# Decoder layer on 8 cores: v of tiles 2 and 3 moved, other PSUM banks, a split tanh and two store queues at the end

### What is the reference?

```python
h = rms_norm(x, norm_pre)                                   # x: 2048 + 64 rows of 1024
u, v, g_sg, x_lru, g_lru = jnp.split(h @ w_in, [...], axis=-1)
z = rms_norm(v.reshape(B, T, SG_HEADS, SG_HEAD_DIM), sg_norm)
y_sg = u * chunk_spatial_mix(z, sg_w, sg_b) * jax.nn.silu(g_sg)
...                                                         # y_lru: conv, gates, recurrence
g_a, g_b = jnp.split(jax.nn.sigmoid(h @ w_merge + b_merge), 2, axis=-1)
merged = g_a * (y_sg @ w_branch_sg) + g_b * (y_lru @ w_branch_lru)
x = x + rms_norm(merged @ w_out, norm_post)
x = x + jax.nn.sigmoid(x @ w_ple_gate + b_ple_gate) * (p_l @ w_ple)
```

### What does the change do?

In the first stage v of tile 2 is done before the transposition of tile 3, and v of tile 3 before that of tile 4, and ScalarE's order there follows. At the end tile 14 uses banks 2 to 5, tile 15 banks 6, 7, 0 and 1, tile 16 banks 2 to 4, with waits to match; the gate of tile 15 signals after each half, and its tanh is done in halves; two of the four last stores are issued by ScalarE's queue.

```diff
-        def bank_g(t): return 2 if t == 15 else 6
-        def bank_p(t): return 4 if t == NT - 1 else 0
+        def bank_g(t): return 2 if t == 14 or t == NT - 1 else 6
+        def bank_p(t): return 4 if t == 14 or t == NT - 1 else 0
...
             transposes(2)
-            for j in range(3, NSTEP):
+
+            for j in (3, 4):
+                v_half(0, j - 1)
+                transposes(j)
+            for j in range(5, NSTEP):
...
-                elif t <= NB:
+                elif t < 14:
                     te.wait_ge(dve_gb, t)
+                elif t == 14:
+                    te.wait_ge(dve_x1s, 16)
                 elif t == 15:
-                    te.wait_ge(dve_x1s, 16)
+                    te.wait_ge(dve_gb, 14)
                 else:
-                    te.wait_ge(act_tgt, 16)
+                    te.wait_ge(act_tgt, 15)
...
-                i.then_inc(pe_G, 1)
+                    if hf or t == 15:
+                        i.then_inc(pe_G, 1)
...
                 if t == NT - 1:
-                    te.wait_ge(dve_x1s, NT + 1)
+                    te.wait_ge(dve_gp, 2 * 14 + 1)
...
+                    elif t == 14:
+                        te.wait_ge(dve_x1s, NT + 1)
+                    elif t == 15:
+                        te.wait_ge(dve_gp, 2 * 13 + 1 + hf)
                     elif t:
                         te.wait_ge(dve_gp, 2 * t - 1 + hf)
...
             copy_hT(0)
             square_x(2)
-            for j in range(1, NSTEP):
+            square_x(3)
+            copy_hT(2)
+            square_x(4)
+            square_v(0, 0)
+            act(out=bsb[:].rearrange("p h t -> p (h t)"), in_=psA[:, 5, :], func=AF.Copy)._wait_ge(pe_nrm, 3).then_inc(act_nrm, 1)
+            square_v(0, 1)
+            for j in range(3, NSTEP):
                 if j + 2 < NT:
                     square_x(j + 2)
                 if j < NT and j % 2 == 0:
                     copy_hT(j)
-                if j == 2:
-                    act(out=bsb[:].rearrange("p h t -> p (h t)"), in_=psA[:, 5, :], func=AF.Copy)._wait_ge(pe_nrm, 3).then_inc(act_nrm, 1)
...
                 g2 = psA[0:n, bank_g(t):bank_g(t) + 2, :].rearrange("p a b -> p (a b)")
+                if t == 15:
+                    for hf in range(2):
+                        act(out=tgt(t)[:, hf * 512:(hf + 1) * 512], in_=g2[:, hf * 512:(hf + 1) * 512], func=AF.Tanh,
+                            scale=0.5)._wait_ge(pe_G, 16 + hf).then_inc(act_tgt, 1)
+                    return
...
+            for q in range(2):
+                se.wait_ge(dve_y, 2 * NT - 1 + q)
+                se.dma_start(out=yout[TPR:NTOK, 512 + q * 256:512 + (q + 1) * 256],
+                             in_=yv(NT - 1)[64:128, q * 256:(q + 1) * 256]).then_inc(d_y[(NT - 1) % 3], 16)
...
             for q in range(2):
                 sp.wait_ge(dve_y, 2 * NT - 1 + q)
-                for hf in range(2):
-                    c0 = hf * 512 + q * 256
-                    sp.dma_start(out=yout[TPR:NTOK, c0:c0 + 256],
-                                 in_=yv(NT - 1)[64 * hf:64 * hf + 64, q * 256:(q + 1) * 256]).then_inc(d_y[(NT - 1) % 3], 16)
+                sp.dma_start(out=yout[TPR:NTOK, q * 256:(q + 1) * 256],
+                             in_=yv(NT - 1)[0:64, q * 256:(q + 1) * 256]).then_inc(d_y[(NT - 1) % 3], 16)
```

More of the change, by code:

```diff
@@ L654, in gate @@
                         for hf in range(2):
-                            mm(psA[64 * hf:64 * hf + 64, 6 + q, 0:256], lhsT=ones_b[:, 0:64], rhs=bghi[:, hf * 512 + q * 256:hf * 512 + q * 256 + 256],
+                            mm(psA[64 * hf:64 * hf + 64, bank_g(t) + q, 0:256], lhsT=ones_b[:, 0:64], rhs=bghi[:, hf * 512 + q * 256:hf * 512 + q * 256 + 256],
                                start=True, stop=False, skip_group_check=True)
@@ L659, in gate @@
                                 s0 = 4 * hf + 2 * q
-                                i = mm(psA[64 * hf:64 * hf + 64, 6 + q, 0:256].rearrange("p (s t) -> p s t", t=128), lhsT=x1T(t)[:, k, 0:64],
+                                i = mm(psA[64 * hf:64 * hf + 64, bank_g(t) + q, 0:256].rearrange("p (s t) -> p s t", t=128), lhsT=x1T(t)[:, k, 0:64],
                                        rhs=wg[:, s0:s0 + 2, k, :], start=False, stop=(k == KC - 1), skip_group_check=True)
@@ L917, in scalar_engine @@
             for q in range(2):
-                act(out=tgt(16)[:, q * 256:(q + 1) * 256], in_=psA[:, 6 + q, 0:256], func=AF.Tanh, scale=0.5)._wait_ge(pe_G, NT + q).then_inc(act_tgt, 1)
+                act(out=tgt(16)[:, q * 256:(q + 1) * 256], in_=psA[:, bank_g(16) + q, 0:256], func=AF.Tanh, scale=0.5)._wait_ge(pe_G, NT + 1 + q).then_inc(act_tgt, 1)
+            for q in range(2):
+                se.wait_ge(dve_y, 2 * NT - 1 + q)
+                se.dma_start(out=yout[TPR:NTOK, 512 + q * 256:512 + (q + 1) * 256],
+                             in_=yv(NT - 1)[64:128, q * 256:(q + 1) * 256]).then_inc(d_y[(NT - 1) % 3], 16)
         def vector_engine():
@@ L1215, in out_gate @@
                 p = psA[:, bank_p(t), cs] if last else psA[:, bank_p(t) + part, :]
-                if part == 0 or last:
-                    ve.wait_ge(act_tgt, t + part + 1)
+                if t >= 15:
+                    ve.wait_ge(act_tgt, 16 + 2 * (t - 15) + part)
+                elif part == 0:
+                    ve.wait_ge(act_tgt, t + 1)
                 stt(out=tgt(t)[:, cs], in0=tgt(t)[:, cs], scalar=1.0, in1=p, op0=ALU.add,
```

### Where does the old version spend its time?

The page is one execution under the profiler, slowest core; times in us unless marked ns, Lnnn a source line. Parts: engine busy times, 40 slices in busy tenths (PEclk is TensorE's granted clock), DMA queues, the critical chain, the costliest instruction groups (busy, mean ns, idle before and its releaser), DMA issues.

```text
span 705.9 us, 10245 instructions; the slowest of 8 cores (703.8 to 705.9 us)
## 1 busy us (share of the span) xinstructions
PE 690.2 (98%) x3846; PEld 327.8 (46%) x3846; DVE 468.3 (66%) x614; ACT 340.0 (48%) x520; POOL 96.1 (14%) x164
## 2 busy tenths in 40 slices
PE   7899999999999999999999999999999999999996
PEld 3354444444554444445444444444444444444443
DVE  2789783889898988989982321413314167888886
ACT  3786436686868586686863112021020134343432
POOL 2469421010100101010111001000010000000000
PEclk9999999999999999999999999999999999999999
DMA  8975083040303123040347411321123495665563
GB/s 168 252 233 90 2 126 54 15 60 1 61 1 60 19 41 59 3 61 1 59 67 152 69 31 31 49 42 31 31 39 52 99 184 135 171 182 170 149 171 121
DMA packets 38842, 58.98 MB, mean 84 GB/s; under 512 B 20165, under 2 KB 20805, under 8 KB 38410
## 3 DMA queue, kind: packets, MB, share of 16 engines
q0 software_dynamic: 12240, 25.20, 23.2%
q1 hardware_dynamic: 26400, 33.05, 16.3%
q10 hardware_dynamic: 154, 0.07, 0.1%
HBM read 69.47 MB, written 9.72 MB: 112 GB/s over the span
## 4 chain that ended last, share of the span: by engine, by line
PE 92%; DMA 2%; DVE 2%; ACT 1%; issue 1%; POOL 1%; POOLq 0%; DVEq 0%; ACTq 0%; SPq 0%
PE psA L454 63%; PE psA L629 8%; PE psA L441 7%; PE psA L671 7%; PE psA L462 2%; PE psA L483 2%; DMA ring<-wst 2%; PE psA L693 2%; PE psA L473 1%; DMA ylru<-xin 1%; PE psA L427 1%; DVE ylru L1218 1%; DVE ylru L1222 0%; DVE ylru L944 0%; DVE ylru L1207 0%
## 5 line engine op out<-in xcount | busy, mean ns | idle before, releaser
L454 PE MATMUL psA<-hT,ring 128*128 128x512 bf16 x1536 | 338.1, 379 | 0.0
L454 PEld LDWEIGHTS psA<-hT,ring 128*128 128x128 bf16 x1536 | 148.6, 98 | 174.5 <-issue 0.4
L1265 POOL DMA_DIRECT2D ring<-wst x80 | 43.3, 551 | 394.6 <-PE psA L494 213.8
L1136 DVE SCALAR_TENSOR_TENSOR S<-S,psA 128x1024 f32<-128x1024 f32 x16 | 19.4, 1220 | 110.1 <-PE psA L454 110.1
L1051 DVE SCALAR_TENSOR_TENSOR mg<-mg,pv 128x1024 f32<-128x1024 f32 x48 | 61.6, 1284 | 20.4 <-ACT mg L771 19.5
L848 ACT ACTIVATE S<-psA,hb 128x1024 f32<-128x1024 f32 x16 | 17.8, 1115 | 118.3 <-PE psA L454 116.9
L1269 POOL TENSOR_TENSOR smalls<-smalls,nhalf 128x1 f32<-128x1 f32 (+1 forms) x67 | 47.2, 712 | 162.9 <-DVE smalls L1182 123.3
L441 PE MATMUL psA<-ring,hT 128*128 128x512 bf16 (+1 forms) x272 | 61.0, 385 | 0.9 <-DMA ring<-wst 0.4
L671 PE MATMUL psA<-hT,zy 128*128 128x512 bf16 x256 | 58.2, 379 | 0.0
L629 PE MATMUL psA<-ring,mg 128*128 128x512 bf16 x256 | 57.7, 379 | 0.1
L454 PE MATMUL psA<-zy,ring 128*128 128x512 bf16 x256 | 56.6, 379 | 0.0
(11 more groups left out here) (152 smaller groups left out, 818.1 us busy)
## 6 DMA issues: line engine op xcount, KB each, us to landing
ring<-wst POOLq DMA_DIRECT2D x80, 256.0 KB, 6.2
hT<-xin SPq DMA_DIRECT2D x16, 512.0 KB, 5.1
yout<-ylru SPq DMA_DIRECT2D x16, 512.0 KB, 3.5
ylru<-xin SPq DMA_DIRECT2D x10, 512.0 KB, 7.5
mg<-xin SPq DMA_DIRECT2D x6, 512.0 KB, 7.2
hT<-wpg POOLq DMA_DIRECT2D x2, 1024.0 KB, 17.1
S<-pin POOLq DMA_DIRECT2D x1, 1056.0 KB, 10.9
wab<-wabx POOLq DMA_DIRECT2D x1, 512.0 KB, 6.4
```

Source lines behind the costliest of these rows:

```text
L454: m = mm(psA[:, BANKS[key][h], :], lhsT=ring[:, i % NRING, k, :], rhs=src[:, k, c0:c0 + 512], start=(k == 0), stop=(k == KC - 1))
L1136: stt(out=ta(v), in0=ta(v), scalar=1.0, in1=pair(("bA", v)), op0=ALU.add, op1=ALU.mult)._wait_ge(pe_bA, v + 1).then_inc(dve_t1, 1)
L1265: ge.dma_start(out=ring[:, i % NRING].rearrange("p k n -> p (k n)"), in_=wst[i]).then_inc(d_o if i >= O0 else d_r[i % NRING], 16)
```

### How fast was the old version?

| | before |
|---|---|
| time, median of 3 runs | 707.55 us (707.49 to 708.14) |
| profiled execution, its own time | 706.99 us |
| its span on the slowest core (cores: 703.8 to 705.9) | 705.9 us |
| PE busy | 690.2 us (98%) |
| DVE / ACT / POOL busy | 468.3 (66%) / 340.0 (48%) / 96.1 us (14%) |
| chain that ended last | PE 92%, DMA 2%, DVE 2%, ACT 1% |
| mean granted TensorE clock of that core | 0.996 |

### Faster or slower?

About level: a run takes 0.23% less time than it did.

| | before | after |
|---|---|---|
| time, median of 16 runs each | 707.54 us | 705.83 us (703.74 to 707.10) |
| ratio to before, 95% interval | | 0.9977 (0.9969 to 0.9984) |
| profiled execution, its own time | 706.99 us | 706.52 us |
| its span on the slowest core (all cores) | 705.9 us (703.8 to 705.9) | 705.4 us (701.3 to 705.4) |
| granted TensorE clock of that core (all cores) | 0.996 (0.994 to 1.000) | 0.992 (0.992 to 1.000) |

The kernel became faster by 0.23%, about 1.6 us. The forecast was 3.7 us, and 705.83 us lies outside its range of 702.4 to 705.5 us.

The account below looks back on a forecast made before the run. TensorE was taken to bound the kernel, busy 98% of the span. Gains of 1.2 us at the start, 2.0 at the end and 0.5 for stores sum to 3.7 us: 707.55 to 703.9 us, range 702.4 to 705.5.

Parts of the forecast that it names:

- TensorE stands 2.59 us ahead of tile 3's transposition, and v of tile 2 can fill that: First stage: v of tile 2 put into TensorE's 2.59 us wait for VectorE's normalised x gains 1.2 us net.
- The risk of a low clock: First stage: new waits keep clock low, four more v groups take 3.35 instead of 1.89 us, 710.9 us; slower 0.03.
- The end: Last stage: other banks and tanh in halves end it about 2.0 us earlier; stores on two queues save about 0.5 us.
- It is kept, since nothing behind waits on a clock of its own: Behind the first stage: its 1.2 us net gain lasts to the kernel's end.

### Why was the prediction wrong?

**The main cause.** The change is two changes of opposite sign. Its last stage saves about 3.4 us: with the last stage's edits alone the kernel took 704.63 us against 708.07 us before, ratio 0.9947. Its first stage, forecast to gain 1.2 us, costs about 1.5 us: with the first stage's edits alone the ratio was 1.0021 (1.0011 to 1.0032). Together they measured 0.9977. What the slowest core loses comes mostly from new waits of TensorE, in which its clock falls to the lower of its two levels (1.2 instead of 2.4 GHz) on some cores, and stays there over v of tiles 2 and 3: on the slowest core after, the granted clock was 0.50 from 24 to 32 us. With extra products of the identity matrix, whose result nobody reads, put into the waits and all else as in the change, the clock was 1.00 on every core from 20 to 40 us and the ratio 0.9947, that of the last stage alone. (Each ratio is to the kernel before, run beside it. The products also fill the wait ahead of tile 2's transposition, which the old order has too; without that part it wasn't tried. In the old order, products in the waits brought next to nothing: 0.9945, against 0.9947 without them.)

A smaller part is the order itself. With the first stage's edits alone, the slowest core's span grew by 1.65 us (707.15 to 708.80, mean over the runs) and the average core's by 0.6 us (705.78 to 706.37). With the waits filled in both orders, the slowest cores of the two orders aren't told apart (703.50 us in the new one, 703.34 in the old), but the new order's average core is still 0.6 us longer (702.58 and 701.97). So holding the clock frees the slowest core; it does not make the new order better than the old one on any of these counts.

**"TensorE stands 2.59 us ahead of tile 3's transposition, and v of tile 2 can fill that": the step that failed.** The forecast took a net gain of 1.2 us from it. Three things were wrong.

First, the size. The 2.59 us was read on the slowest core alone. On cores 1, 2, 5, 6 and 7 of the same execution that wait was 1.49 or 1.50 us, on core 4 1.97 us, and core 0 had none. On the slowest core, core 3, x came late: the squaring of tile 3's x waited 2.03 us for its transfer.

Second, the transposition that was put behind v is what VectorE waits for. It feeds the copy of tile 3's hT, and VectorE's next normalisation stands behind that copy in its order. Two cores show it that kept the full clock and transposed tile 2 at nearly the same time, 20.68 us before and 20.64 us after. In each fence the rows are the transposition of tile 3, VectorE's copy, its next normalisation, the transposition of tile 5, v of tile 4, and v of tile 6. The timeline of core 5 before, then of core 7 after:

```profile
22.77 0.61 PE L427 MATMUL psA<-ident,ylru 128*128 128x128 bf16 x8 [1.49 <-DVE ylru L944]
...
23.42 0.69 DVE L950 COPY hT<-psA 128x1024 bf16<-128x1024 bf16 x1 [0.65 <-PE psA L427]
24.03 1.27 DVE L944 SCALAR_TENSOR_TENSOR ylru<-mg,smalls,ylru 128x1024 bf16<-128x1024 f32 x1
...
27.87 0.61 PE L427 MATMUL psA<-ident,ylru 128*128 128x128 bf16 x8
28.32 1.89 PE L441 MATMUL psA<-ring,hT 128*128 128x512 bf16 x8
...
33.60 1.89 PE L441 MATMUL psA<-ring,hT 128*128 128x512 bf16 x8 [0.24 <-ACT hT L730]
```

```profile
24.18 0.61 PE L427 MATMUL psA<-ident,ylru 128*128 128x128 bf16 x8
...
24.83 0.69 DVE L974 COPY hT<-psA 128x1024 bf16<-128x1024 bf16 x1 [0.55 <-PE psA L427]
25.43 1.27 DVE L968 SCALAR_TENSOR_TENSOR ylru<-mg,smalls,ylru 128x1024 bf16<-128x1024 f32 x1
...
28.96 0.61 PE L427 MATMUL psA<-ident,ylru 128*128 128x128 bf16 x8 [0.97 <-DVE ylru L968]
29.41 1.89 PE L441 MATMUL psA<-ring,hT 128*128 128x512 bf16 x8
...
34.34 1.89 PE L441 MATMUL psA<-ring,hT 128*128 128x512 bf16 x8
```

VectorE's copy and its next normalisation come 1.4 us later, and TensorE waits 0.97 us for VectorE ahead of tile 5. v of tile 4 starts 1.09 us later and v of tile 6 0.74 us later, with no loss of clock at all. By the first projection 0.18 us of this is left on these two cores (86.04 and 86.22 us). TensorE was made to work earlier, and the engine that feeds it later. Over the eight cores of the profiled executions TensorE's waits from 19 us to the first projection grew from 3.1 to 4.8 us on average.

Third, the clock. On two of the eight cores after, the granted clock from 20 to 30 us was 0.61 and 0.59, and v of tiles 2 and 3 took 3.57 us each. That is 2 x (3.57 - 1.89) = 3.36 us more than at the full clock. Two more cores lost it over v of tile 2 alone, which took 3.01 and 3.36 us. The worst core before lost 2.0 us so (3.57 + 2.21 - 2 x 1.89, core 2). On that core before, no wait stood between the two groups, and the clock was back at 1.00 from 28 us, within the 2.21 us of the second. After, the second v group stands behind a new wait of 0.88 us, and the clock was still at the low level there. On the slowest core after, no single wait from 19 to 33 us was above 1.51 us. The Trainium skill, in "TensorE: Matmul & The Clock Gate", section "A second HAM failure mode: psum-queue depth-cycling", tells of a kernel that goes round PSUM banks, in which short idle times between groups of matmuls make the clock swing between its two levels; the trace agrees as far as the clock fell and came back here with only such waits.

**The metric is the slowest of eight cores.** In seven of the 16 runs of the change some core had a mean clock of 0.992; their median is 706.52 us, and that of the other nine 705.61 us. The fastest run, 703.74 us, had no core below 0.996. With the first stage's edits alone a core had 0.992 in five of nine runs; in the 17 runs of the kernel before beside them none was below 0.993. The clock averaged over all cores didn't fall: it was 0.996 before and 0.997 with these edits. What grew is the loss of the worst core, and a loss that strikes a core now and then reaches the slowest of eight in about half of the runs.

**The risk of a low clock was named, and left out of the sum.** The forecast's strongest way to slower was four more v groups at 3.35 instead of 1.89 us, 710.9 us, and it gave a slower kernel a chance of 0.03. The kernel didn't become slower, but the mechanism came in part: two groups on the worst cores, not four, and the end's gain covered it. Weighed into the first stage's term of 1.2 us, rather than kept as a remote rival, it would have lowered that term.

**The end: right in mechanism, undersized.** The forecast had TensorE about 1.5 us and VectorE's last result about 2.0 us earlier, and the stores 0.5 us shorter, 2.5 us in all. Measured from the output projection of tile 16, TensorE's last product came 1.95 us earlier, VectorE's last result 2.52 us earlier, and what follows it is 0.77 us shorter, 3.29 us in all. This surplus of 0.8 us, which wasn't foreseen, hid part of the first stage's miss. For TensorE, two waits went away, 0.99 us ahead of the gate of tile 14 and 0.52 us inside that tile's product with `ple`, 1.5 us together; without them the starts behind them moved up by 1.15 and 0.68 us, so the waits as listed were shorter than what they cost.

**"It is kept, since nothing behind waits on a clock of its own": right, for the loss.** From the first projection to the output projection of tile 16 both kernels take 592.29 us, so the first stage's loss, 2.79 us between the two slowest cores, arrived at the end undiminished.

### What carries over to other kernels?

An idle time of the busiest engine isn't free to fill: ask what the instruction that you push back feeds, and follow it into the engine that the idle time waits for. Where the metric is the slowest core, read a wait on all cores, and price a low clock as a chance for every core. Products into a free bank, where TensorE would wait anyway, held the clock here and gave back what the new order lost on the slowest core; in the old order they brought next to nothing.

### What was not expected of the hardware?

The same instructions on cores of one launch kept the full clock or not: with the first stage's edits alone, core 0 had 1.00 and core 6 0.64 from 20 to 30 us, though both waited 1.21 us ahead of v of tile 2 and 0.88 and 0.87 us ahead of v of tile 3. They differ in what came before: the wait ahead of tile 2's transposition was 1.65 us on core 6, and there was none on core 0, where x came in time. That wait alone doesn't decide it: with the whole change, core 7 waited 0.76 us there and kept 1.00, while core 0 didn't wait and had 0.83. What does decide it stays open. In the two profiled executions before and after, the granted clock was 1.00 from 90 to 600 us on all eight cores, with TensorE busy for 99% of the stretch or more.
